# Reordering scores, copies and value turns in the recurrence and the attention of a hybrid decoder layer

**Trace summary.** How to read it: one execution, slowest core, us unless ns; L and a number is a source line. 1 busy time by engine, 2 the same in 40 slices (tenths; PEclk the granted TensorE clock), 3 DMA queues, 4 the chain that set the end, 5 groups by cost and what they waited for, 6 DMA issues and landing times. The chain is left out here.

```text
span 1338.5 us, 23354 instructions
## 1 busy us (share of the span) xinstructions
PE 1281.2 (96%) x9240; PEld 1058.0 (79%) x9240; DVE 904.1 (68%) x1560; ACT 571.1 (43%) x1098; POOL 87.9 (7%) x144
## 2 busy tenths in 40 slices
PE   5999999999899999969999999999999999999997
PEld 4888989898666767648888888888888888788886
DVE  5376868683587556684578777777777766665555
ACT  6422333322476455672446333333333333554443
POOL 4000000000000000001000111111111111100000
PEclk8999999999999999989999999999999999999999
DMA  6211111111002010006312445444544457886663
GB/s 207 63 32 33 32 33 33 33 33 33 1 2 64 1 33 2 33 2 230 117 47 68 166 145 178 167 137 148 181 162 161 136 180 267 313 316 192 195 172 126
DMA packets 98795, 149.69 MB, mean 112 GB/s; under 512 B 6768, under 2 KB 55920, under 8 KB 98688
## 3 DMA queue, kind: packets, MB, share of 16 engines
q1 hardware_dynamic: 88784, 115.17, 26.6%
q0 software_dynamic: 9904, 33.05, 7.0%
HBM read 108.08 MB, written 40.11 MB: 111 GB/s over the span
## 5 line engine op out<-in xcount | busy, mean ns | idle before, releaser
L348 PE MATMUL ps<-a_hi,w_hi 128*128 128x352 f32 (+2 forms) x576 | 208.1, 361 | 7.5 <-DVE a_lo L470 2.9
L349 PE MATMUL ps<-a_lo,w_hi 128*128 128x352 f32 (+2 forms) x576 | 200.2, 348 | 0.0
L350 PE MATMUL ps<-a_hi,w_lo 128*128 128x352 f32 (+2 forms) x576 | 200.1, 347 | 0.0
L348 PEld LDWEIGHTS ps<-a_hi,w_hi 128*128 128x128 f32 x576 | 109.3, 190 | 20.2 <-DVE a_lo L470 3.3
L350 PEld LDWEIGHTS ps<-a_hi,w_lo 128*128 128x128 f32 x576 | 109.3, 190 | 8.4
L349 PEld LDWEIGHTS ps<-a_lo,w_hi 128*128 128x128 f32 x576 | 109.6, 190 | 7.2
L2177 PE MATMUL ps<-a_hi,w_hi 128*128 128x512 f32 x276 | 107.5, 389 | 0.0
L2179 PE MATMUL ps<-a_lo,w_hi 128*128 128x512 f32 x276 | 107.4, 389 | 0.0
L2180 PE MATMUL ps<-a_hi,w_lo 128*128 128x512 f32 x276 | 107.4, 389 | 0.0
L1234 DVE TENSOR_TENSOR_SCAN beta<-beta,ones 128x272 f32<-128x272 f32 (+5 forms) x112 | 92.9, 871 | 15.0 <-ACT beta L1180 15.0
L2265 PE MATMUL ps<-a_hi,w_hi 128*128 128x512 f32 x248 | 96.6, 389 | 1.3 <-DVE a_lo L2022 1.3
(11 more groups left out here) (315 smaller groups left out, 2763.6 us busy)
## 6 DMA issues: line engine op xcount, KB each, us to landing
f_spill<-h_res SPq DMA_DIRECT2D x77, 256.0 KB, 2.1
w_raw<-in_w_in_dram SPq DMA_DIRECT2D x24, 512.0 KB
w_raw<-in_w_gate_dram SPq DMA_DIRECT2D x11, 1024.0 KB, 6.2
h_res<-in_w_up_dram SPq DMA_DIRECT2D x11, 1024.0 KB, 5.3
gain<-in_w_down_dram POOLq DMA_DIRECT2D x44, 256.0 KB, 3.3
w_raw<-f_spill SPq DMA_DIRECT2D x39, 256.0 KB, 3.3
d_spill<-h_res POOLq DMA_DIRECT2D x22, 256.0 KB, 4.5
d_spill<-gain POOLq DMA_DIRECT2D x22, 256.0 KB, 5.1
```

Of the source, the lines that this page charges most:

```text
L348: nc.tensor.matmul(psum, wh, ah, start=k == 0, stop=False)
L349: nc.tensor.matmul(psum, wh, al, start=False, stop=False)
L350: last = nc.tensor.matmul(psum, wl, ah, start=False, stop=k == KT - 1)
```

**Old kernel.**

| what | value |
|---|---|
| median of 3 runs | 1339.32 us |
| the profiled execution's own time | 1340.47 us |
| its span | 1338.5 us |
| TensorE matmul (PE) busy | 1281.2 us, 96% |
| TensorE weight load (PEld) busy | 1058.0 us, 79% |
| VectorE (DVE) busy | 904.1 us, 68% |
| ScalarE (ACT) busy | 571.1 us, 43% |
| GpSimd (POOL) busy | 87.9 us, 7% |
| mean granted TensorE clock | 0.988 of full |

**Computes.**

```python
def hybrid_layer(h, key_valid, lower_bound, ...):      # 1024 tokens + 16 meta tokens, D_MODEL 1024
    u = rmsnorm(h, norm1_g)
    proj = u @ w_in
    sb_q, sb_k, sb_v, hg_q, hg_f, hg_i, hg_g = jnp.split(proj, cuts, axis=-1)
    ...
    o_sb = stick_breaking_attention(...)                # 8 heads of 64
    o_sb = group_rmsnorm(merge_heads(o_sb), sb_norm_g, SB_HEADS)
    ...
    o_hg = hgrn2_chunkwise(...)                         # 4 heads of 128, chunks of 128, carried state
    o_hg = group_rmsnorm(merge_heads(o_hg), hg_norm_g, HG_HEADS) * jax.nn.silu(hg_g)
    h = h + jnp.concatenate([o_sb, o_hg], axis=-1) @ w_out
    u2 = rmsnorm(h, norm2_g)
    return h + (jax.nn.silu(u2 @ w_gate) * (u2 @ w_up)) @ w_down

# one block of 128 queries of the attention
z = jnp.einsum('bhqd,bhkd->bhqk', qb, k) * scale
log_one_minus = jnp.where(visible, jax.nn.log_sigmoid(-z), 0.0)
later = lax.cumsum(log_one_minus, axis=3, reverse=True) - log_one_minus
w = jnp.where(visible, jnp.exp(jax.nn.log_sigmoid(z) + later), 0.0)
out = jnp.einsum('bhqk,bhkd->bhqd', w, v)
```

**Change tried.** In the recurrence the second half's scores stand between the two value turns, and the meta turn follows q1; ScalarE's order and the order of the banks follow. The first turn waits for the second third of the values instead of the last. At the start of the attention the first two scores stand ahead of the q0 projection. In the attention the copy of a finished half stands ahead of the copy of the next turned weights, and the squares are taken from that copy in SBUF, later, instead of from PSUM. Two entries of the table that fills projections between pieces move by one piece. On GpSimd the last two pieces of sums and the four row transfers change places, three of the transfers wait for earlier steps, and the last sums are taken at step 14 instead of 11.

```diff
@@ -93,13 +93,13 @@
 
 
 
-HEAD_USES = ["a0", "a1", "a2", "b0", "b1", "b2", "bt0", "bt1", "bm", "q0", "q1", "g0", "g1"]
+HEAD_USES = ["a0", "a1", "a2", "b0", "b1", "b2", "bt0", "bt1", "q0", "q1", "bm", "g0", "g1"]
 PAIR_USES = HEAD_USES[:11]
 NEXT_USES = ["a0", "a1", "a2", "q0", "b0", "b1", "b2", "bt0", "bt1", "bm", "q1"]
 LATE_USES = ["a0", "a1", "a2", "q0", "b0", "b1", "b2", "bt0", "bm", "q1", "bt1"]
 THIRDS = [slice(0, 352), slice(352, 704), slice(704, L)]
 
-FIRST_USES = ["a0", "b0", "a1", "b1", "a2", "b2"] + HEAD_USES[6:]
+FIRST_USES = ["a0", "b0", "a1", "b1", "a2", "b2", "bt0", "q0", "q1", "bt1", "bm", "g0", "g1"]
 USES = [(j, u) for j in range(8) for u in (FIRST_USES if j == 0 else HEAD_USES if j < 4 else
                                  PAIR_USES if j == 4 else NEXT_USES if j == 5 else LATE_USES)]
 USE = {ju: n for n, ju in enumerate(USES)}
@@ -118,12 +118,13 @@
 
 
 FIRST_FILL = {2: ["b0.0"], 3: ["b0.1"], 4: ["b1.0"], 6: ["b1.1"], 7: ["b2.0"], 8: ["b2.1"], 9: ["bt0"],
-              10: ["bt1", "bm"], 12: ["q1.0"], 13: ["q1.1"]}
+              10: ["bt1"], 11: ["bm"], 12: ["q1.0"], 13: ["q1.1"]}
 LATER_FILL = {2: ["a0.0"], 3: ["a0.1"], 4: ["a1.0"], 5: ["a1.1"], 6: ["a2.0"], 7: ["a2.1"], 8: ["q0.0"], 9: ["q0.1"],
               10: ["b0.0", "b0.1"], 11: ["b1.0", "b1.1"], 12: ["b2.0", "b2.1"], 13: ["bt0", "bm"],
               14: ["q1.0"], 15: ["q1.1"], 16: ["bt1"]}
+LAST_FILL = {**LATER_FILL, 2: [], 3: ["a0.0", "a0.1"]}
 FILL = {}
-for _pair, _fill in enumerate((FIRST_FILL, LATER_FILL, LATER_FILL)):
+for _pair, _fill in enumerate((FIRST_FILL, LATER_FILL, LAST_FILL)):
     for _m, _parts in _fill.items():
         FILL.setdefault(_pair * PER_PAIR + _m, []).extend((5 + _pair, _part) for _part in _parts)
 
@@ -568,7 +569,7 @@
             elif kind == "g":
                 last = turned_group(slots[1], 1, cols, bank(b), steps=steps)
             elif kind == "bt":
-                pe.wait_ge(p_evac.sem, p_evac.done(USE[j, "b2"] + 1))
+                pe.wait_ge(p_evac.sem, p_evac.done(USE[j, "b2" if part else "b1"] + 1))
                 for c in range(UNIT):
                     a = part * HALF + c * P
                     last = nc.tensor.transpose(bank(b)[:, c * P:(c + 1) * P], bv[:, par, a:a + P], ident[:])
@@ -713,14 +714,17 @@
                     project(pe, j, "b1")
                     unit_sums(pe, 2 * h)
                     project(pe, j, "b2")
-                for u in ("bt0", "bt1", "bm"):
-                    project(pe, j, u)
+                project(pe, j, "bt0")
                 if h >= 0:
                     unit_scores(pe, 2 * h + 1)
+                    project(pe, j, "bt1")
                 project(pe, j, "q0")
                 if h >= 0:
                     unit_growth(pe, 2 * h + 1)
                 project(pe, j, "q1")
+                if h < 0:
+                    project(pe, j, "bt1")
+                project(pe, j, "bm")
                 if h >= 0:
                     unit_outputs(pe, 2 * h + 1)
                 if j < HG_HEADS:
@@ -777,13 +781,16 @@
                     evacuate(act, j, "b1")
                     roots(2 * h)
                     evacuate(act, j, "b2")
-                for u in ("bt0", "bt1", "bm"):
-                    evacuate(act, j, u)
+                evacuate(act, j, "bt0")
                 if h >= 0:
                     keys(2 * h + 1)
+                    evacuate(act, j, "bt1")
                 high_chunk(act, ("A", j + 1))
                 evacuate(act, j, "q0")
                 evacuate(act, j, "q1")
+                if h < 0:
+                    evacuate(act, j, "bt1")
+                evacuate(act, j, "bm")
                 if h >= 0:
                     outputs(2 * h + 1)
                 if j < HG_HEADS:
@@ -994,7 +1001,7 @@
                 pair, b, lo, hi, width, buf = PIECES[n]
                 kv, w = pair % 2, hi - lo
                 if b == 0:
-                    pe.wait_ge(p_evac.sem, p_evac.done(USE[4 + pair, "q0" if pair else "q1"] + 1))
+                    pe.wait_ge(p_evac.sem, p_evac.done(USE[4 + pair, "q0" if pair else "bm"] + 1))
                 if b == 4 and hi == width and pair:
                     pe.wait_ge(p_evac.sem, p_evac.done(USE[4 + pair, "q1"] + 1))
                 if n >= 2:
@@ -1048,10 +1055,10 @@
                 if lo == 0 and b % 4 == 3:
                     last.then_inc(av_done.sem, 1)
 
-            project(pe, HG_HEADS + 1, "q0")
             pe.wait_ge(h_mixed.sem, h_mixed.done(2 * HG_HEADS))
             score(0)
             score(1)
+            project(pe, HG_HEADS + 1, "q0")
             for n in range(NP):
                 if n + 2 < NP:
                     score(n + 2)
@@ -1185,24 +1192,29 @@
 
             def out_evac(e):
                 act.wait_ge(av_done.sem, av_done.done(e + 1))
+                nc.scalar.activation(mixed[:, e // 2, X_PARTS[e % 2]], bank(5), ACT.Copy).then_inc(av_evac.sem, 1)
+
+            def out_square(e):
+                act.wait_ge(av_evac.sem, av_evac.done(e + 1))
                 if e:
                     act.wait_ge(s_sum.sem, s_sum.done(e))
-                nc.scalar.activation(squares, bank(5), ACT.Square).then_inc(s_square.sem, 1)
-                nc.scalar.activation(mixed[:, e // 2, X_PARTS[e % 2]], bank(5), ACT.Copy).then_inc(av_evac.sem, 1)
+                nc.scalar.activation(squares, mixed[:, e // 2, X_PARTS[e % 2]], ACT.Square).then_inc(s_square.sem, 1)
 
             def evacuate_filled(n):
                 for j, u, piece in filling(n):
                     if piece != 0:
                         evacuate(act, j, u)
 
-            evacuate(act, HG_HEADS + 1, "q0")
             act.wait_ge(h_mixed.sem, h_mixed.done(2 * HG_HEADS))
             sigmoids(0)
             sigmoids(1)
+            evacuate(act, HG_HEADS + 1, "q0")
             for n in range(NP):
                 if n + 2 < NP:
                     sigmoids(n + 2)
                 w = len(tiles_of(n))
+                if n - 1 in HALF_ENDS:
+                    out_evac(HALF_ENDS.index(n - 1))
                 act.wait_ge(t_done.sem, t_done.done(2 * n + 2))
                 nc.scalar.activation(turned_to(0, w), turned(0, w), ACT.Copy).then_inc(pt_first.sem, 1)
                 if n in SCALAR_COPIES:
@@ -1211,13 +1223,14 @@
                     head_norm_scalar(act, SUMS_AT[n], bank(n % 2)[:, HALF - 8:HALF])
                 evacuate_filled(n)
                 if n - 1 in HALF_ENDS:
-                    out_evac(HALF_ENDS.index(n - 1))
+                    out_square(HALF_ENDS.index(n - 1))
                 for part in range(2):
                     if n - part in CHUNK_AT:
                         high_chunk(act, CHUNK_AT[n - part], None, part)
                 for t, half in SPLIT_AT.get(n, []):
                     split_scalar(act, t, half)
             out_evac(7)
+            out_square(7)
 
         def attention_vector(dve):
             def weigh(n):
@@ -1425,12 +1438,12 @@
                 for p in range(CHUNKS_GU - 2):
                     down_piece(p)
                 pool.wait_ge(product_done.sem, product_done.done(len(PRODUCTS)))
+                down_piece(CHUNKS_GU - 2)
                 bring_back(0, 1)
-                bring_back(1, 2)
-                down_piece(CHUNKS_GU - 2)
-                bring_back(2, 4)
-                bring_back(3, 6)
+                bring_back(1, 1)
                 down_piece(CHUNKS_GU - 1)
+                bring_back(2, 2)
+                bring_back(3, 2)
                 pool.wait_ge(d_stored.sem, 32 * CHUNKS_GU)
                 pool.dma_start(gain[:], final_g.rearrange("(a n) -> a n", a=1).to_broadcast([P, D]))\
                     .then_inc(gain3.sem, 16)
@@ -2090,7 +2103,7 @@
                         f_sums(FG - 1, q - 4)
                     elif q == 7:
                         down_sums(CHUNKS_GU - 2)
-                    elif q == 11:
+                    elif q == 14:
                         down_sums(CHUNKS_GU - 1)
                     if q >= FG + 6 and (q - 6) % FG < 4:
                         down_add((q - 6) // FG - 1, (q - 6) % FG)
```

**Outcome.** Change in run time: -0.99%.

The kernel takes 1326.15 us where the kernel before took 1339.18 us in the same comparison: a ratio of 0.9901, 95% interval 0.9889 to 0.9912, or 13.0 us less. A second comparison of the changed kernel gave 0.9909 (0.9894 to 0.9924).

The account below looks back on a forecast made before the run. The prediction took TensorE, busy 96% of the span, to bound the kernel. Its terms, +1 - 3 - 4 - 1.5 - 0.5 + 2 - 1 = -7 us, gave 1332.3 us, range 1328 to 1337.

Parts of the forecast that it names:

- Two scores ahead of the projection at the attention's start: Attention start: the projection covers TensorE's wait for the first sigmoids and VectorE is a piece ahead afterwards; 3 us saved.
- The key projection moved by one piece: Attention body: the projection that waits 2.2 us for a value copy moves one piece later; 1.5 us saved.
- ScalarE and VectorE hand 2 us back in the attention: Attention body: ScalarE and VectorE hand back part of the gains there; 2 us lost.
- The half's copy ahead of the turned weights: Attention body: values wait 5.8 us in five places; perhaps 4 us goes, the rest passing to the turned weights' copy.
- Recurrence: Recurrence: 3.5 us of waits go over four heads, but a weight copy some 3 us later costs slightly more; +1 us.
- The outputs, expected to wait: Recurrence: the later weight copy eats the slack before the outputs; slower case, 4 us stalls per head including two other places.
- The meta turn in the attention: Attention body: the meta turn moved by one piece gives about 0.5 us.
- Down projection: Down projection start: the 1.3 us wait for a low part goes with the reordered transfers; about 1 us saved.

**Why the prediction was wrong.**

The direction and the places were right, and the size was not: 13.0 us instead of 7. The main cause of the outcome is that TensorE's waits in the attention and the recurrence went, and that the other engines gave hardly any of this back: its idle time fell by 10.1 us of the 13.5 us by which the span is shorter. A stretch of half clock behind one of these waits went with it, worth 1.7 us. Two single parts show the two halves of the cause: with the start of the attention alone put back the kernel took 1331.78 us against 1327.16, 4.6 us; with one key projection alone put back to the piece behind a value turn it took 1330.51 us, and 1328.64 us when the idle time that this makes was filled with transposes that nobody needs.

Three steps failed: the recurrence was forecast to get slower, ScalarE and VectorE were to hand 2 us back, and the wait of the key projection was priced without the clock behind it. One by one:

- **Two scores ahead of the projection at the attention's start: forecast 3 us, measured 3.3 us between the traces.** Right. The projection fills the wait for the first sigmoids, and VectorE has two scans done when it ends; TensorE's idle time up to the first value copy fell from 4.2 to 1.2 us. Put back, it cost 4.6 us, with a half clock on top in the profiled execution (granted clock 0.65 and 0.50 in the two windows behind the waits).
- **The key projection moved by one piece: forecast 1.5 us, measured 4.0 us between the traces.** The term was mis-sized. It took the 2.2 us wait and a deduction. The wait itself is about 2 us of the time: with the wait back and no low clock behind it one execution took 1328.88 us, against medians of 1326.15 and 1327.16 us for the changed kernel. But in the profile before, the clock behind the wait fell to a mean of 0.58 for 4 us, which is 1.7 us more. No row that the forecast used had the clock of this stretch; the windows over it had (0.88 over the 14 us around it).
- **ScalarE and VectorE hand 2 us back in the attention: this step failed.** No row stood behind it, and in the stretches up to the last pair's second query copy nothing of the kind is to be seen. With the start of the attention put back and 4.8 us lost there, the way from there to the first FFN product took 329.98 us, against 330.14 and 330.30 us in the changed kernel. What does pass on is inside the next term.
- **The half's copy ahead of the turned weights: forecast 4 of 5.8 us; about 2.5 us by the run with it put back, 3.3 us between the traces at most.** Too high. The waits for the half's copy are gone, but those for ScalarE's copies of turned weights grow from 6.3 to 11.8 us, as the same engine now makes these second. At four half ends 2.3 us of 3.7 us were won; at a fifth, with 2.1 us, nothing; VectorE and ScalarE are busy throughout there. With the order put back the kernel took 1328.96 us, a ratio of 0.9916 to the kernel before, against 0.9901 and 0.9909.
- **Recurrence: forecast 1 us slower, measured 1.7 us faster between the traces.** This step failed, though the delay behind it was rightly forecast: the weight copy is 2.7 us later. In the three middle heads the balance came out as forecast. TensorE's 0.9 us at the turns went, it waits 0.57 us for the meta keys and as long for the gates instead, and each head is 0.3 to 0.4 us longer, 1.1 us in all. But the forecast set a loss against the gain of all four heads, and it left out the first pass. The first pass, in which no scores run yet, got 1.7 us shorter up to the next head's first value copy, as waits of 1.1 us at its turns and 0.9 us for a gate behind it went. The last head keeps its gain, since it has neither of the two new waits behind it, and got 1.1 us shorter. The outputs, expected to wait, don't. With the recurrence's order alone put back all of this is as before and the recurrence 1.6 us longer. The whole kernel was no slower then (1326.90 us, 0.9902), because the attention's end and the output projection were 1.3 us shorter with a shorter low clock in that profile. As far as the runs show this is luck: two runs with the new order of the recurrence had the short low clock too.
- **The meta turn in the attention: forecast 0.5 us, measured 0.7 us** as the difference of the traces between the value copy before it and the next query copy.
- **Down projection: forecast 1 us, measured 1.6 us.** The wait of 1.3 us for a low part went, and with it a 2.9 us wait of VectorE for rows that now come before they are asked for. This is read from the traces; the transfers weren't tried alone.
- **Left out: the output projection is 1.2 us longer.** The attention ends in idle stretches and a low clock. It ends earlier by 13.2 us, but the low clock ends only 10.3 us earlier, so 5.7 us of it instead of 2.9 us fall on the dense products behind.

Four terms were thus off in the same direction: the 2 us given back, the recurrence by 2.7 us, the key projection by 2.5 us, the down projection by 0.6 us. The half's copy (0.7 us between the traces) and the output projection (1.2 us) were off in the other. Together that is 7.8 - 1.9 = 5.9 us of the 6.5 us by which the two profiles differ from the forecast; the rest lies in terms of 0.3 us and less.

The Trainium skill, in "ScalarE: Activation LUTs", section "Table sets: the hidden batching unit", advises to batch activations by table set. The trace agrees that a change of set costs: a square root between sigmoids brings two loads of 1.28 us each, and the one ahead of the value copy makes most of the 2.2 us wait.

**What to carry to other kernels.**

Read the granted clock of the stretch behind each idle time of TensorE before the idle time is priced: a 2.2 us wait was worth 2 us in one execution and 4 us in another. Count the passes that have the gain and those that have the loss: here the first pass and all four heads had waits to lose, and only three heads got the two new ones. Deduct what other engines give back only where a row shows them without slack in that stretch, and follow a delayed copy to the wait that it makes, with the length of that wait. Where a copy is put ahead of another on one engine, expect part of the wait to pass to the other, here more than half, and all of it where the other engines are busy throughout.

**What was not expected of the hardware.**

Behind idle times of 0.9 to 2.2 us TensorE's granted clock fell to half for about 3.4 us in some profiles and not in others: with the key projection put back, behind the same 2.2 us wait, it stayed at 1.00 where the kernel before had 0.58. Sixteen transposes without use, 1.9 us of work, made a kernel 1.9 us faster in the median. With 10 to 14 us at half clock at the attention's end instead of 6.8 us, the same instructions took 1.0 to 1.5 us longer.
